# Memory-value projections reordered in a hybrid mixer, and out-projection weight splits moved in three attention stages

## What was changed

In the hybrid mixer, `mv` 0 and 1 leave the list of jobs that is spread over the diagonal steps, which shifts the jobs left among the steps, and run between the scores of the first forgetting pairs: scores 0, `mv` 0, the last HGRN sum, scores 1, `mv` 1. The banks of PSUM are named by hand there, and jobs cycle through four banks in place of eight. The split of out-projection chunk 0 goes ahead of the pairs' exponentials and maxima, and its high part to the room of `hat`; chunk 1 is split in the last pair's step, chunks 2 and 3 after the pairs. In the even mixer chunks 0 and 1 are split in step 8 (ACT in steps 9 and 10 before, DVE in 10 and 11). In the latent mixer chunks 0 and 1 are split in steps -1 and 0 (ACT in 3 and 4, DVE in 4 and 5 before), chunk 2 in step 8 and chunk 3 after the steps.

```diff
     final_gain, heads_lo = place("heads_lo", [P, KT, S])
-    hat, _ = place("hat", [P, NT, D])
+    hat, hat_r = place("hat", [P, NT, D])
     gate, _ = place("gate", [P, 2, S])
     hidden, _ = place("hidden", [P, 2, S])
...
     latent_sq, latent_mean, latent_rms, latent_hat, latent_act, latent_dve = (signal(f"latent_{n}") for n in ("sq", "mean", "rms", "hat", "act", "dve"))
 
 
-    turn, emptied_by = [0], [None] * 8
+    turn, cycle, emptied_by = [0], [8], [None] * 8
 
     def bank(PE, emptied, b=None):
         if b is None:
-            b = turn[0] % 8
+            b = turn[0] % cycle[0]
             turn[0] += 1
         if emptied_by[b]:
...
     kc = KT // 2
 
     def out_hi_part(at, ch):
+        if at == MIX_PARTS and ch == 0:
+            return flat(hat_r[:, :, :]).rearrange("p (k n) -> p k n", k=kc)
         return arena_r[:, at + ch * kc * 512:at + (ch + 1) * kc * 512].rearrange("p (k n) -> p k n", k=kc)
...
         PE.wait_ge(*loaded(w))
         pe_project_T(PE, (l, "mk", n), weights(w, KT, 512), (n % 4) * P, P, memT, product_out[l, "mk", n])
 
-    def pe_mem_v(PE, l, n):
+    def pe_mem_v(PE, l, n, b=None):
         w = (l, f"wv{n // 2}")
         PE.wait_ge(*loaded(w))
-        pe_project_N(PE, (l, "mv", n), weights(w, KT, 512), 0, 512, n % 2, memT, product_out[l, "mv", n])
+        pe_project_N(PE, (l, "mv", n), weights(w, KT, 512), 0, 512, n % 2, memT, product_out[l, "mv", n], b=b)
 
     def act_mem_k(ACT, l, n):
...
     N_CH = S // CH // NT
     W_IN_AT = {"q": 0, "z": 512, "vh": 1024, "hg": 1536, "qf": 2048, "kf": 2560, "vf": 3072, "fg": 3584}
     JOBS = [("vf", 0), ("vf", 1)] + [(part, j) for part in ("qf", "kf") for j in range(4)] + [("fg", 0)]
-    JOBS += [("mk", n) for n in range(4, 8)] + [("mv", 0), ("mv", 1)]
+    JOBS += [("mk", n) for n in range(4, 8)]
     jobs_at, rest = [], list(JOBS)
     for n in range(len(SPREAD)):
...
                 pe_job(PE, l, part, j)
-        for step in range(len(SPREAD) + 2):
+        cycle[0] = 4
+        for step in range(len(SPREAD) + 1):
             if step < len(SPREAD):
                 for part, j in jobs_at[step]:
...
         n_pairs = HEADS_F // 2
         weigh = lambda j: pe_pair_weigh(PE, st, j, fox_room, 4 + j, lambda e, kt: vf[:, kt, (2 * j + e) * HD:(2 * j + e + 1) * HD], b=6 + j % 2)
-        for step in range(-1, n_pairs + 1):
+        PE.wait_ge(*fox_c[l, "lo"])
+        PE.wait_ge(*product_out[l, "kf", 3])
+        pe_fox_scores(PE, l, 0)
+        pe_mem_v(PE, l, 0, 4)
+        pe_linear_sums(PE, l, HEADS_H - 1, 6)
+        pe_fox_scores(PE, l, 1)
+        pe_mem_v(PE, l, 1, 5)
+        for step in range(1, n_pairs + 1):
             if step + 1 < n_pairs:
-                s = step + 1
-                if s == 0:
-                    PE.wait_ge(*fox_c[l, "lo"])
-                    PE.wait_ge(*product_out[l, "kf", 3])
-                rows_of_head = lambda e: slice(e * HD, (e + 1) * HD)
-                pe_pair_scores(PE, st, s, lambda e: [
-                    (qf[rows_of_head(e), s, :], kf[rows_of_head(e), s, :]),
-                    (fox_pick[e * HD:e * HD + 40, 2 * s + e:2 * s + e + 1].to_broadcast([40, S]), fm_parts[e * HD:e * HD + 40])])
+                pe_fox_scores(PE, l, step + 1)
             if step == 1:
                 pe_linear_heads(PE, l)
-            if step >= 1:
-                pe_pair_turn(PE, st, step - 1, fox_room)
+            pe_pair_turn(PE, st, step - 1, fox_room)
             if step >= 2:
                 weigh(step - 2)
         pe_out(PE, st, CROSS_NORM(l), MIX_PARTS, (2, 7), lambda: weigh(n_pairs - 1))
 
+    def pe_fox_scores(PE, l, s):
+        rows_of_head = lambda e: slice(e * HD, (e + 1) * HD)
+        pe_pair_scores(PE, ("mix", l), s, lambda e: [
+            (qf[rows_of_head(e), s, :], kf[rows_of_head(e), s, :]),
+            (fox_pick[e * HD:e * HD + 40, 2 * s + e:2 * s + e + 1].to_broadcast([40, S]), fm_parts[e * HD:e * HD + 40])])
+
     def pe_diagonal_sums(PE, l, s):
         r = s % 2
-        b = diag_at[l, s] = bank(PE, picked[l, s])
+        b = diag_at[l, s] = bank(PE, picked[l, s], 6 + s % 2)
         PE.wait_ge(*spread_q[l, s])
         for j in range(4):
             t = PE.matmul(psum[32 * j:32 * j + 32, b, :], ones[:, 0:32], flat(xds[:, r, 2 * j:2 * j + 2]), start=True, stop=True)
         t.then_inc(*spread_sum.tick((l, s)))
 
     def pe_linear_scores(PE, l, h):
...
-    def pe_linear_sums(PE, l, h):
+    def pe_linear_sums(PE, l, h, b=None):
         dst, vs = aT[:, h % 2, :], slice(h * P, (h + 1) * P)
         PE.wait_ge(*lin_added[l, h])
         PE.wait_ge(*product_out[l, "vh", 1])
-        b = lin_at[l, h, "out"] = bank(PE, lin_out[l, h])
+        b = lin_at[l, h, "out"] = bank(PE, lin_out[l, h], b)
         PE.matmul(psum[:, b, 0:P], dst[:, 0:P], vh[:, 0, vs], start=True, stop=True, skip_group_check=True)
         PE.matmul(psum[:, b, P:S], dst[:, P:S], vh[:, 0, vs], start=True, stop=False, skip_group_check=True)
...
         for j in range(2):
             act_job(ACT, l, "vh", j)
         act_diagonal(ACT, l, 0)
-        for step in range(len(SPREAD) + 2):
+        for step in range(len(SPREAD)):
             if step + 1 < len(SPREAD):
                 act_diagonal(ACT, l, step + 1)
-            if step < len(SPREAD):
-                for part, j in jobs_at[step]:
-                    act_job(ACT, l, part, j)
+            for part, j in jobs_at[step]:
+                act_job(ACT, l, part, j)
             if step % 2 == 1 and step > 2:
-                h = step // 2 - 1
-                ACT.wait_ge(*lin_summed[l, h])
-                ACT.activation(oh[:, :, h * P:(h + 1) * P], psum[:, lin_at[l, h, "out"], 0:S].rearrange("p (i n) -> p i n", i=NT),
-                               ACTF.Copy).then_inc(*lin_out.tick((l, h)))
+                act_linear_out(ACT, l, step // 2 - 1)
+        act_out_hi(ACT, st, MIX_PARTS, 0)
+        act_pair_exp(ACT, st, 0, fox_room)
+        act_mem_v(ACT, l, 0)
+        act_linear_out(ACT, l, HEADS_H - 1)
         ACT.wait_ge(*lin_out[l, HEADS_H - 1])
         ACT.wait_ge(*lin_added[l, HEADS_H - 1])
         ACT.activation(oh_sq, oh, ACTF.Square).then_inc(*oh_act.tick(l))
+        act_pair_exp(ACT, st, 1, fox_room)
+        act_mem_v(ACT, l, 1)
         n_pairs = HEADS_F // 2
-        for step in range(n_pairs + 2):
-            if step < n_pairs:
+        for step in range(1, n_pairs + 2):
+            if 2 <= step < n_pairs:
                 act_pair_exp(ACT, st, step, fox_room)
             if step == 1:
                 for k in range(0, HEADS_H, 2):
                     act_store(ACT, st, k, 2, heads_turned[l, k], small[:, l:l + 1])
-            if 1 <= step <= n_pairs:
+            if step == n_pairs:
+                act_out_hi(ACT, st, MIX_PARTS, 1)
+            if step <= n_pairs:
                 act_pair_T(ACT, st, step - 1, fox_room)
             if step >= 2:
                 act_store(ACT, st, 4 + step - 2, 1, weighed[st, step - 2])
-            if step >= 2:
-                act_out_hi(ACT, st, MIX_PARTS, step - 2)
+        for ch in (2, 3):
+            act_out_hi(ACT, st, MIX_PARTS, ch)
         act_out(ACT, CROSS_NORM(l))
+
+    def act_linear_out(ACT, l, h):
+        ACT.wait_ge(*lin_summed[l, h])
+        ACT.activation(oh[:, :, h * P:(h + 1) * P], psum[:, lin_at[l, h, "out"], 0:S].rearrange("p (i n) -> p i n", i=NT),
+                       ACTF.Copy).then_inc(*lin_out.tick((l, h)))
 
     def act_diagonal(ACT, l, s):
...
-        for step in range(len(SPREAD) + 2):
+        for step in range(len(SPREAD) + 1):
             if step + 1 < len(SPREAD):
                 dve_diagonal(DVE, l, step + 1)
...
                     DVE.tensor_tensor(dst[:, cs], ps[:, cs], dg[:, cs], ALU.add)
                 half = lambda ap: ap[0:BL].rearrange("p (T n) -> p T n", T=NT)[:, :, 0:BL]
                 DVE.tensor_tensor(half(dst), half(ps), half(dg), ALU.add).then_inc(*lin_added.tick((l, h)))
+        fox_max = lambda s: dve_pair_max(DVE, st, s, fox_room, hy_mask, float(DH_F) ** -0.5)
+        fox_max(0)
+        dve_out_lo(DVE, st, MIX_PARTS, 0)
         ss = stat[:, 8:8 + NT * HEADS_H]
         DVE.wait_ge(*oh_act[l])
         DVE.tensor_reduce(ss, by_head(oh_sq), AX.X, ALU.add).then_inc(*oh_done.tick((l, "ss")))
         DVE.wait_ge(*oh_done[l, "ss"])
         DVE.tensor_scalar(ss, ss, 1.0 / DH_H, EPS, ALU.mult, ALU.add).then_inc(*oh_done.tick((l, "mean")))
-        fox_max = lambda s: dve_pair_max(DVE, st, s, fox_room, hy_mask, float(DH_F) ** -0.5)
-        fox_max(0)
+        fox_max(1)
         DVE.tensor_tensor(oh, oh, hg, ALU.mult).then_inc(*oh_done.tick((l, "gated")))
         DVE.wait_ge(*head_rms[l])
         DVE.wait_ge(*oh_done[l, "gated"])
         DVE.tensor_tensor(by_head(oh), by_head(oh), bc(ss, NT * HEADS_H, P), ALU.mult).then_inc(*oh_done.tick((l, "scaled")))
         n_pairs = HEADS_F // 2
-        for step in range(n_pairs + 2):
-            if 1 <= step < n_pairs:
+        for step in range(1, n_pairs + 2):
```

(49 more changed lines are left out.)

## The computation

```python
def hybrid_mixer(h, w_in, lb, out_norm_w, fox_bf, w_out):
    z = h @ w_in
    hq, hf, hi, hg, fq, fk, fv, ff = jnp.split(z, offsets, axis=-1)
    ...
    o_h = hgrn2_chunk_scan(heads(q_h, 4), heads(k_h, 4), heads(hi, 4), heads(logf_h, 4))
    o_h = rms_norm(o_h.transpose(0, 2, 1, 3), out_norm_w).reshape(B, S, HGRN_WIDTH)
    o_h = o_h * jax.nn.silu(hg)
    logf_f = jax.nn.log_sigmoid(ff + fox_bf)
    o_f = forgetting_attention(heads(fq, 8), heads(fk, 8), heads(fv, 8), logf_f.transpose(0, 2, 1))
    ...
    return jnp.concatenate([o_h, o_f], axis=-1) @ w_out

def memory_cross_attention(h, m, wq, wk, wv, wo):
    q = (h @ wq).reshape(B, S, CROSS_HEADS, CROSS_DH)
    k = (m @ wk).reshape(B, M, CROSS_HEADS, CROSS_DH)
    v = (m @ wv).reshape(B, M, CROSS_HEADS, CROSS_DH)
    ...

def first_block(x, mem, ...):
    for l in range(2):
        x = x + 0.5 * swiglu(rms_norm(x, ffn1_norm[l]), ...)
        x = x + hybrid_mixer(rms_norm(x, mix_norm[l]), ...)
        x = x + memory_cross_attention(rms_norm(x, cross_norm[l]), rms_norm(mem, mem_norm[l]), ...)
        x = x + 0.5 * swiglu(rms_norm(x, ffn2_norm[l]), ...)

# second block: feed-forward, mixer, feed-forward, twice; the first mixer is
# _even_mixer (compressed, selected, window and dilated attention), the second
# _mla_mixer (latent attention); both end in  ... @ w_out
```

## Where the time went without the edit

| | |
|---|---|
| median of 3 runs | 2550.63 us (2549.17 to 2551.09) |
| the profiled execution's own time | 2550.61 us |
| its span | 2549.3 us |
| busy, share of the span | PE 2387.0 us (94%), DVE 1392.3 us (55%), ACT 1167.3 us (46%) |
| chain that ended last, by engine | PE 86%, DVE 8%, ACT 4%, issue 1% |
| mean granted TensorE clock | 0.962 of full speed |

### Its profile

How to read it: one execution, slowest core, us unless ns; L and a number is a source line. 1 busy time by engine, 2 the same in 40 slices (tenths; PEclk the granted TensorE clock), 3 DMA queues, 4 the chain that set the end, 5 groups by cost and what they waited for, 6 DMA issues and landing times.

```text
span 2549.3 us, 30661 instructions
## 1 busy us (share of the span) xinstructions
PE 2387.0 (94%) x12338; PEld 1949.4 (76%) x12338; DVE 1392.3 (55%) x2101; ACT 1167.3 (46%) x1928; POOL 33.7 (1%) x50
## 2 busy tenths in 40 slices
PE   7999997999999999979899899999899999987998
PEld 6888565778878885657788788786688788755886
DVE  5563764365665638643565665434466566434655
ACT  5453433354454535433454545314455455343553
POOL 0001000000000010000000000000000000000000
PEclk9999998999999999979899999979899999998999
DMA  7672331356656624214466466341466566413563
GB/s 225 185 230 81 133 120 49 129 165 191 184 170 187 206 99 161 100 37 145 137 193 198 135 198 195 125 133 67 124 184 188 174 180 192 160 51 106 174 198 108
DMA packets 446118, 383.59 MB, mean 150 GB/s; under 512 B 12558, under 2 KB 376091, under 8 KB 445851
## 3 DMA queue, kind: packets, MB, share of 16 engines
q1 hardware_dynamic: 445706, 380.58, 48.2%
q10 hardware_dynamic: 272, 1.05, 0.1%
HBM read 380.54 MB, written 1.05 MB: 150 GB/s over the span
## 4 chain that ended last, share of the span: by engine, by line
PE 86%; DVE 8%; ACT 4%; issue 1%; POOL 1%; DMA 1%; ACTq 0%; DVEq 0%; SPq 0%
PE psum L445 26%; PE psum L468 18%; PE psum L450 13%; PE psum L707 8%; PE psum L715 7%; PE psum L569 3%; PE psum L1262 2%; PE psum L676 2%; PE psum L698 1%; DVE arena_r L407 1%; DVE ring_r L554 1%; PE psum L629 1%; PE psum L298 1%; DVE hat L282 1%; PE psum L882 1%
## 5 line engine op out<-in xcount | busy, mean ns | idle before, releaser
L445 PE MATMUL psum<-arena_r 128*128 128x512 f32 x2816 | 709.8, 394 | 4.5 <-ACT arena_r L402 4.5
L445 PEld LDWEIGHTS psum<-arena_r 128*128 128x128 f32 x2816 | 522.9, 191 | 106.2 <-DVE arena_r L313 5.0
L468 PE MATMUL psum<-arena_r 128*128 128x512 f32 x2112 | 513.0, 392 | 6.5 <-DVE arena_r L517 6.5
L468 PEld LDWEIGHTS psum<-arena_r 128*128 128x128 f32 x2112 | 385.2, 188 | 82.5 <-issue 9.7
L407 DVE TENSOR_TENSOR arena_r<-gu_w,arena_r 128x1024 fp32r<-128x1024 f32 x352 | 429.1, 1222 | 7.6 <-ACT arena_r L402 7.6
L450 PEld LDWEIGHTS psum<-arena_r 128*128 128x128 f32 x2816 | 385.0, 191 | 27.5
L450 PE MATMUL psum<-arena_r 128*128 128x256 f32 x2816 | 393.4, 283 | 0.0
L485 ACT ACTIVATE arena<-psum 128x512 f32<-128x512 f32 x176 | 105.2, 597 | 626.9 <-PE psum L450 626.9
L510 DVE TENSOR_TENSOR arena<-psum,arena 128x512 f32<-128x512 f32 x176 | 121.6, 691 | 494.1 <-ACT arena L485 493.7
L402 ACT ACTIVATE arena_r<-gu_w 128x1024 fp32r<-128x1024 f32 x352 | 368.7, 1051 | 0.0
L418 DVE TENSOR_TENSOR arena_r<-dn_w,arena_r 128x1024 fp32r<-128x1024 f32 x176 | 214.5, 1219 | 3.5 <-ACT arena_r L413 3.5
(11 more groups left out here) (272 smaller groups left out, 2144.1 us busy)
## 6 DMA issues: line engine op xcount, KB each, us to landing
gu_w<-in_ffn_w_gate SPq DMA_DIRECT2D x176, 512.0 KB, 4.0
gu_w<-in_ffn_w_up SPq DMA_DIRECT2D x176, 512.0 KB, 5.4
dn_w<-in_ffn_w_down SPq DMA_DIRECT2D x176, 512.0 KB, 5.9
ring<-in_w_in SPq DMA_DIRECT2D x14, 2048.0 KB, 8.4
ring<-in_ev_w_in SPq DMA_DIRECT2D x5, 2048.0 KB, 8.0
ring<-in_cross_wk SPq DMA_DIRECT2D x4, 2048.0 KB, 9.7
ring<-in_cross_wv SPq DMA_DIRECT2D x4, 2048.0 KB, 9.3
ring<-in_w_out SPq DMA_DIRECT2D x4, 2048.0 KB, 8.5
```

The source lines that it names most:

```text
L445: PE.matmul(psum[:, g, :], gu_hi_t[:, s, j, k * P:(k + 1) * P], flat(hT_parts[:, k, :, :]), start=(k == 0), stop=False, skip_group_check=True)
L468: t = PE.matmul(psum[:, ACC[2 * i + half], :], l[:, s, i * P:(i + 1) * P], r[:, s, half * 512:(half + 1) * 512], start=(b == 0 and p == 0) ...
```

## Forecast, written ahead of the run

No engine bounds the hybrid pairs, which go round between DVE, ACT and PE. From 2550.6 us, 20 us gained in two hybrid layers, latent even, 1 us lost in the even mixer: about 2531 us, range 2521 to 2542.

## On the chip

The kernel now needs 0.89% less time.

The changed kernel takes 2526.4 us (median of 6 runs, 2520.34 to 2530.95) where the one before takes 2549.9 us (6 runs, 2544.47 to 2551.09): a ratio of 0.9911, 95% interval 0.9893 to 0.9929. That is 23.5 us or 0.9% faster, against 2531 us predicted.

A forecast was written before the change was run, and what follows sets the result against it.

The forecast's parts named there:

- The sum per hybrid layer: Hybrid mixer: 13.9 - 4 + 1 = about 11 us gained per layer, 10 counted for waits unseen.
- lost cover: Hybrid mixer, ahead of the last HGRN addition: about 4 us come back as waiting for the last diagonal sums.
- the last term: Hybrid mixer, last HGRN addition to out-projection: 39.28 us become an estimated 38, counted as 1 us gained.
- 38 us with the projections inside: Hybrid mixer, last HGRN addition to out-projection: estimated length with both value projections included, 39.28 us before.
- The way to a slower end: First hybrid split waits for late weights, delaying exponential and head norm; 20 us lost, early splits cost 6: 2557; slower 0.03.
- The latent mixer: Three low splits leave the chain, 6 us won; two splits ahead of maximum 0 at loop start, 6 us lost.
- The even mixer: Step 8's splits wait behind the second value projection and hold up the next diagonal: 1 us lost.

The follow-up runs named there:

- the second block: Even and latent mixers' splits alone moved as in the change, against the kernel before: 2549.37 us, ratio 0.9992.

## Review

### Why the prediction came out right in its time, and what its sum did not tell apart

The main cause of the gain is that the splits of the out-projection's weights left the loop of attention pairs in the two hybrid mixers. With those splits alone moved the kernel took 2532.37 us against 2550.43 (ratio 0.9933), 18 us of the whole change's 23.5. For each pair TensorE turns the probabilities with a diagonal of inverse sums that VectorE makes behind the pair's maximum. Before, a split of 1.90 us on ScalarE and, behind it, one of 2.29 us on VectorE stood ahead of the next pair's maximum in VectorE's program, so TensorE waited 6.82 and 5.51 us for two of the diagonals; without them it waited 3.15 and 1.84 us. The clock rose as well: from the first turn of probabilities to the out-projection the granted clock was 0.64 before and 0.82 after. In the first layer that stretch became 8.7 us shorter, 6.9 by less idle time of TensorE and 1.8 by shorter busy time. The 12 matmuls of a turn took 2.90 us at the lower level (1.2 GHz, granted clock 0.50) and 1.50 to 1.58 us at the higher (2.4 GHz, 1.00). The Trainium skill, "TensorE: Matmul & The Clock Gate", section "What's actually happening", says that the clock gate opens by how busy TensorE has lately been; the trace agrees, with 2.90 us behind the waits of 6.82 and 5.51 us and 1.50 us where TensorE had been busy for all of the 18.90 us ahead. The last wait alone does not settle it: one turn of the kernel before took 2.90 us behind a wait of 1.12 us, where TensorE had been busy for 6.74 of the 11.20 us ahead.

**The time (2531 us, 2521 to 2542).** Measured 2526.4 us. Of the hybrid mixers 10 us per layer were forecast and 10.34 and 10.42 us came.

**The sum per hybrid layer (13.9 us of value projections laid beside other work, less 4 us of lost cover, plus 1 us).** As an account of stretches of time its terms were sized well: the last addition of HGRN scores came 9.33 us earlier (381.48 to 372.15), so 4.6 us of the 13.93 came back as lost cover, and from that addition to the out-projection 39.2 us became 38.1. As an account of the cause it misleads, because the last term, forecast as 1 us, is the difference of two larger ones. Up to the first turn the value projections lengthened the way by 7.6 us (11.28 to 18.87), so 6.3 us of them were hidden, and with 4.6 us lost ahead 1.7 us are left to them; from the first turn on, the absent splits saved 8.7 us (27.93 to 19.23). In the second layer the same stretches, taken from the stage's start, give 0.5 and 10.1 us. The prediction named the middle splits as part of the change, but gave them no price of their own, and its "38 us with the projections inside" held both; whether its author had the two sizes right, its text does not show. The run with the value projections alone moved settles where the gain came from: 2547.54 us against 2550.43, ratio 0.9989. The Trainium skill, "Perfetto Trace Analysis", section "Optimization Strategy", says that interleaving regimes with different contended engines may help; here that alone gave 0.1%. Making what blocks an engine start sooner, which the same section also asks for, gave most of the gain, 18 us.

**The lost cover.** The prediction's reason was right: waits for the diagonal sums grew from 1.1 to 4.2 us in the first hybrid mixer. The clock took most of the rest: from the stage's start to the last addition of scores TensorE's idle time grew by 2.7 us (5.74 to 8.46), and its busy time fell by 12.0 us (168.86 to 156.89), 2.0 less than the 13.93 that left. One such row is a key projection behind the 3.42 us wait, 4.96 us where one of its shape took 3.69 us earlier in the same profile. Whether the shift of the jobs by one slot had a share in where the wait fell was not tried.

**The way to a slower end (the first split waiting for its weights and holding back exponential and head norm).** It happened, and cost little. (On VectorE the low part of that split stands behind the first maximum, ahead of the head norm's sum, and not ahead of all maxima as the section on the change has it.) ScalarE stood idle 6.33 us until the load landed:

```profile
376.54 1.91 ACT L552 ACTIVATE hat_r<-ring 128x2048 fp32r<-128x2048 f32 x1 [6.33 <-DMA ring<-in_w_out]
```

From the last addition of scores to the first turn TensorE was busy throughout (18.90 us of 18.90), so the delay fell behind the value projections. With them put back into the last diagonal step and the changed order kept, TensorE waited 7.13 us for the head norm, and the kernel, without the edits of the second block, took 2534.79 us. So in the changed order the value projections hide that wait. But the order is not the only one: where the splits alone were moved, the first one went ahead of the head norm's sum while TensorE and ScalarE were still making its input, and the way to the first turn (11.02 us) was no longer than before (11.28). Beyond that run the whole change shortened the hybrid stages by only 2.5 and 1.8 us.

**The latent mixer (6 us won, 6 lost).** Both sides of the account were there, the second too large. TensorE's waits for the diagonals fell from 13.4 to 6.8 us, and its wait at the start of the loop grew from 0.7 to 4.9 us, behind a high split of 1.81 us and a low split of 2.29 us that now stand ahead of the first maximum. The stage gained 1.55 us, 0.9 less than these two waits make, and where that went was not looked for.

**The even mixer (1 us lost).** Wrong in its sign by a small sum: the stage gained 1.40 us. The new delay was real (TensorE waited 3.37 us for a diagonal for which it had not waited before), but an equal wait of 3.30 us two turns later went with the splits that left. What was gained is busy time at a higher clock: over the last five turns, up to the out-projection, TensorE's idle time stayed (6.35 and 6.41 us), and its busy time fell from 15.80 to 14.32 us as the granted clock rose from 0.77 to 0.92; why it rose with the idle time unchanged stays open. With the even and latent stages alone changed, their lengths were those of the full change, 199.31 and 130.26 us.

### What to carry to other kernels

In a loop that goes round between engines, look at what each engine's program holds between two steps of the round, not at its busy time: two rounds that each held 4.2 us of splitting, on engines about half idle, cost 8.7 us in the first stage, because the next maximum stood behind it in the same queue. When independent work is moved, price the place that it leaves and the place where it arrives separately, and give every other part of the change a price of its own: a sum that nets them can be right while its cause is wrong. Filling idle time with matmuls was worth little here by itself. It hid one wait that the new order had made, but moving the splits alone to other places did without it.

### What the runs showed that was not expected

The even and latent stages repeat within 0.13 us between profiles of kernels that share their code (199.30 and 199.31, 130.26 and 130.26 us changed; 200.66 to 200.79 and 131.77 to 131.82 us in four profiles unchanged), while the first hybrid stage, with the same code, was 236.98 us in one profile and 238.46 us in another. So stage lengths tell the small gains of the second block apart, which the kernel's time could not (ratio 0.9992, interval 0.9982 to 1.0001), and a difference of a hybrid stage under 1.5 us says nothing by itself.
